# Expert rows fetched by indirect DMA and transposed on the tensor engine; seven experts' outputs stored as rows and added in pairs during the last expert

**Profile.** The page is one execution under the profiler, slowest core; times in us unless marked ns, Lnnn a source line. Parts: engine busy times, 40 slices in busy tenths (PEclk is TensorE's granted clock), DMA queues, the critical chain, the costliest instruction groups (busy, mean ns, idle before and its releaser), DMA issues.

```text
span 2201.5 us, 53357 instructions
## 1 busy us (share of the span) xinstructions
PE 2126.1 (97%) x24524; PEld 1537.2 (70%) x24524; DVE 733.9 (33%) x1610; ACT 415.4 (19%) x871; POOL 25.3 (1%) x49
## 2 busy tenths in 40 slices
PE   6999999999999999999999999999999999999987
PEld 4766667768999976676677666766666566666655
DVE  4343454535766443543454421010101010000113
ACT  2411442111000023213522111011111011011112
POOL 0000000000000000000000000000000000000000
PEclk9999999999999999999999999999999999999999
DMA  6222222233334443122222328989898988989850
GB/s 246 96 78 79 87 88 80 92 124 131 135 134 151 138 148 126 68 80 88 96 71 98 115 96 317 393 308 387 320 365 338 353 343 341 354 322 382 318 224 24
DMA packets 64326, 425.68 MB, mean 193 GB/s; under 512 B 7648, under 2 KB 9952, under 8 KB 20192
## 3 DMA queue, kind: packets, MB, share of 16 engines
q1 hardware_dynamic: 59936, 408.58, 50.1%
q0 software_dynamic: 3472, 12.89, 1.5%
q10 hardware_dynamic: 688, 0.72, 0.1%
HBM read 414.58 MB, written 7.58 MB: 192 GB/s over the span
## 4 chain that ended last, share of the span: by engine, by line
PE 92%; DVE 4%; ACT 1%; issue 1%; DMA 1%; POOL 0%; DVEq 0%; SPq 0%; ACTq 0%
PE PJ L606 27%; PE Q L1190 17%; PE Q L1123 7%; PE Q L1218 6%; PE Q L1219 5%; PE PJ L1123 5%; PE Q L1191 4%; PE PJ L725 3%; PE Q L618 2%; PE Q L1167 2%; PE Q L1236 2%; PE Q L591 1%; PE Q L631 1%; PE Q L613 1%; PE PJ L1199 1%
## 5 line engine op out<-in xcount | busy, mean ns | idle before, releaser
L606 PE MATMUL PJ<-u,ring 128*128 128x320 f32 x2112 | 599.3, 438 | 11.4 <-ACT mix L1451 6.8
L606 PEld LDWEIGHTS PJ<-u,ring 128*128 128x128 f32 x2112 | 398.3, 191 | 184.0 <-issue 19.4
L1190 PE MATMUL Q<-ring,mix 128*32 128x256 f32 (+1 forms) x4224 | 289.9, 361 | 1.1 <-ACT mix L1676 0.9
L1191 PE MATMUL Q<-mix 128*32 128x256 f32 (+1 forms) x1344 | 281.0, 362 | 0.0
L1190 PEld LDWEIGHTS Q<-ring,mix 128*32 128x32 f32 x4224 | 170.2, 110 | 73.8 <-issue 9.2
L2428 DVE TENSOR_TENSOR mix<-mix,Q 128x256 f32<-128x256 f32 (+1 forms) x72 | 28.7, 399 | 576.4 <-PE Q L1191 351.1
L1191 PE MATMUL Q<-ring,mix 128*32 128x256 f32 (+1 forms) x960 | 197.7, 361 | 0.0
L1190 PE MATMUL Q<-mix 128*32 128x256 f32 (+1 forms) x2688 | 189.5, 363 | 0.0
L1191 PEld LDWEIGHTS Q<-mix 128*32 128x32 f32 x1344 | 142.9, 109 | 11.0
L1190 PEld LDWEIGHTS Q<-mix 128*32 128x32 f32 x2688 | 107.5, 109 | 59.6 <-issue 9.1
L1218 PE MATMUL Q<-mix 128*32 128x256 f32 x1728 | 129.7, 379 | 0.0
(11 more groups left out here) (459 smaller groups left out, 2773.5 us busy)
## 6 DMA issues: line engine op xcount, KB each, us to landing
ring<-in_slabs_dram SPq DMA_DIRECT2D x122, 1024.0 KB, 4.9
ring<-in_xslabs_dram SPq DMA_DIRECT2D x110, 1024.0 KB, 7.2
mix<-in_xslabs_dram SPq DMA_DIRECT2D x106, 1024.0 KB, 7.3
ring<-in_xslabs_dram SPq DMA_DIRECT2D x38, 768.0 KB, 5.6
mix<-in_xslabs_dram SPq DMA_DIRECT2D x26, 768.0 KB, 6.1
sts<-in_st_ssd_dram POOLq DMA_DIRECT2D x2, 1024.0 KB, 8.8
out_ssd_s_dram<-sts POOLq DMA_DIRECT2D x2, 1024.0 KB, 4.1
cst<-in_cst_dram SPq DMA_DIRECT2D x1, 1678.0 KB, 14.8
```

What stands on the lines that cost most here:

```text
L606: last = mmul(out, w[:, k - k0, j * 128:(j + 1) * 128], rhs[:, k, :], start=(start and k == k0), stop=(stop and k == k1 - 1))
L1190: mmul(out[TW * t:TW * t + TW, :], xg[:, k, TW * t:TW * t + TW], wa[:, k, :], start=(k == 0), stop=(k == KT - 1))
L1191: last = mmul(out[3 * TW:, :], xg[:, k, TW * a:TW * a + TW], wb[:, k, :], start=(k == 0), stop=(k == KT - 1))
```

**Old kernel.**

- time, median of 3: 2203.77 us (2203.23 to 2204.98)
- span of the profiled execution: 2201.5 us
- TensorE busy: 2126.1 us (97%)
- TensorE weight load busy: 1537.2 us (70%)
- VectorE / ScalarE / GpSimd busy: 733.9 / 415.4 / 25.3 us
- DMA: 425.68 MB, mean 193 GB/s
- HBM read / written: 414.58 / 7.58 MB
- first to last matmul of an expert's gate and up (from the trace): 1334.3 to 2095.0 us

**Reference program.**

```python
D_MODEL = 1024
...
N_EXPERTS = 8
TOP_K = 2
...
def swiglu(x, wg, wu, wd):
    return (jax.nn.silu(x @ wg) * (x @ wu)) @ wd

def moe_swiglu(x, w_router, wg, wu, wd):
    logits = (x @ w_router).astype(F32)
    top_v, top_i = lax.top_k(logits, TOP_K)
    top_w = jax.nn.softmax(top_v, axis=-1)
    combine = jnp.einsum('blk,blke->ble', top_w, jax.nn.one_hot(top_i, N_EXPERTS, dtype=F32)).astype(x.dtype)
    y = jnp.zeros_like(x)
    for e in range(N_EXPERTS):
        y = y + combine[..., e:e + 1] * swiglu(x, wg[e], wu[e], wd[e])
    return y
...
        else:
            h = h + moe_swiglu(u, prm['w_router'][j], prm['w_ex_gate'][j], prm['w_ex_up'][j], prm['w_ex_down'][j])
```

**Modification.** Routing now also computes, for each token and each of its two experts, a row number. The token rows `utok` are stored to DRAM (`rows_d`), token numbers are scattered by six indirect DMAs into a table of slots, and the table is read back. For experts 2 to 8 one indirect DMA fetches 96 rows into `xrow`, and eight transposes (`rows_turn`) take the place of the 24 matmuls of `gather`. The outputs `yg` of experts 1 to 7 are stored as rows to `back_d`; their `sel_turn`, `scatter` and `add_y` are gone. During the last expert, for each of three token tiles, two indirect DMAs fetch each token's two rows, VectorE weighs and adds them, eight transposes turn them (`pair_turn`), and VectorE adds them to `h`; a pick that fell on expert 8 reads a row of zeros. Expert 8 alone goes through `sel_turn` and `scatter` after its down projection, and `down` of the last expert waits for the pair additions. The second pass for crowded experts is kept as it was.

```diff
@@ -178,6 +180,15 @@
         lbt = sb("lbt", [128, 8, 2])
         lbv = sb("lbv", [128, DEPTH, 2, 2])
         ridx = sb("ridx", [128, 3, 8], U32)
+        tok_id = sb("tok_id", [128, 3], U32)
+        put_row = sb("put_row", [128, 3, 2], U32)
+        get_row = sb("get_row", [128, 3, 2], U32)
+        slot_tok = sb("slot_tok", [128, NE], U32)
+        blank = sb("blank", [128, 8])
+        blank_id = sb("blank_id", [128, N_SLOT // 128], U32)
+        rows_d = nc.dram_tensor("rows_scratch", [T + 1, DM], F32, kind="Internal").ap()
+        slot_d = nc.dram_tensor("slot_scratch", [T * NE, 1], U32, kind="Internal").ap()
+        back_d = nc.dram_tensor("back_scratch", [N_SLOT + 1, DM], F32, kind="Internal").ap()
 
         at = [0]
 
@@ -332,9 +343,19 @@
         yg = xpart(DM)
         RK = xpart(3 * NE * (GROUPS + 1)).rearrange("p (t c) -> p t c", t=3)
         CB = xpart(3 * NE * (GROUPS + 1)).rearrange("p (t c) -> p t c", t=3)
-        rt = xpart(3 * 64).rearrange("p (t c) -> p t c", t=3)
+        rt = xpart(3 * 112).rearrange("p (t c) -> p t c", t=3)
+        xrow = xpart(DM)
         warm = sb("warm", [128, 1])
         flag = sb("flag", [128, 1], mybir.dt.int32)
+        blank_set, blank_out, tok_set = sem("blank_set"), sem("blank_out"), sem("tok_set")
+        rows_out, put_done, slot_in = sem("rows_out"), sem("put_done"), sem("slot_in")
+        xrow_in, back_out = sem("xrow_in"), sem("back_out")
+        pair_in = [sem(f"pair_in{i}") for i in range(2)]
+        pair_mul, pair_sum, pair_turned, pair_add = sem("pair_mul"), sem("pair_sum"), sem("pair_turned"), sem("pair_add")
+
+        uf, bf = u[:, :, :].rearrange("p k t -> p (k t)"), BR[:, :, :, :].rearrange("p a q t -> p (a q t)")
+        pair = [(a[:, 0:DM], a[:, DM:2 * DM]) for a in (uf, bf)]
+
         X_NAMES = ("selw", "sel", "selt_pe", "selt", "xg_pe", "xg", "silu", "hid", "hidt_pe", "hidt", "yg", "scat", "hadd",
                    "slab_done")
         main = {n: sem("x_" + n) for n in X_NAMES}
@@ -569,6 +590,55 @@
 
                 pool.wait_ge(*ml_dve.at(l, "br"))
                 pool.dma_start(pt, pT[l]).then_inc(ple_in, 16)
+                if l == 0:
+
+                    pool.wait_ge(blank_set, 2)
+                    pool.dma_start(rows_d[T:T + 1, :].rearrange("a (p c) -> (a p) c", p=128), blank[:]).then_inc(blank_out, 16)
+                    pool.dma_start(back_d[N_SLOT:N_SLOT + 1, :].rearrange("a (p c) -> (a p) c", p=128), blank[:]).then_inc(blank_out, 16)
+                    pool.dma_start(slot_d[0:N_SLOT, :].rearrange("(p s) a -> p (s a)", p=128), blank_id[:]).then_inc(blank_out, 16)
+                    pool.wait_ge(blank_out, 48)
+                    pool.dma_start(back_d[0:N_SLOT, :].rearrange("(p e) c -> e p c", e=NE)[NE - 1],
+                                   back_d[N_SLOT:N_SLOT + 1, :].to_broadcast([CAP, DM])).then_inc(blank_out, 16)
+
+            pool.wait_ge(*rt_act.at(0, "utok1"))
+            pool.dma_start(rows_d[0:256, :].rearrange("(t p) c -> p t c", p=128), utok[:, 0:2, :]).then_inc(rows_out, 16)
+            pool.wait_ge(*rt_act.at(0, "utok2"))
+            pool.dma_start(rows_d[256:T, :], utok[0:T - 256, 2, :]).then_inc(rows_out, 16)
+            pool.wait_ge(blank_out, 64)
+            pool.wait_ge(tok_set, 1)
+            pool.wait_ge(*rt_dve.at(0, "put"))
+            for t, (t0, t1) in enumerate(TT):
+                for c in range(2):
+                    pool.indirect_dma_start(slot_d[:, :], bass.IndirectOffsetOnAxis(ap=put_row[0:t1 - t0, t, c:c + 1], axis=0),
+                                            tok_id[0:t1 - t0, t:t + 1], None).then_inc(put_done, 16)
+            pool.wait_ge(put_done, 16 * 6)
+            pool.dma_start(slot_tok[0:CAP, :], slot_d[0:N_SLOT, :].rearrange("(p e) a -> p (e a)", e=NE)).then_inc(slot_in, 16)
+            pool.wait_ge(slot_in, 16)
+            pool.wait_ge(rows_out, 32)
+
+            def fetch(e):
+
+                if e > 1:
+                    pool.wait_ge(main["xg_pe"], e + 1)
+                pool.indirect_dma_start(xrow[0:CAP, :], None, rows_d[:, :],
+                                        bass.IndirectOffsetOnAxis(ap=slot_tok[0:CAP, e:e + 1], axis=0)).then_inc(xrow_in, 16)
+
+            fetch(1)
+            for e in range(NE - 1):
+                if e + 2 < NE:
+                    fetch(e + 2)
+                pool.wait_ge(main["yg"], e + 2)
+                pool.dma_start(back_d[0:N_SLOT, :].rearrange("(p e) c -> e p c", e=NE)[e], yg[0:CAP, :]).then_inc(back_out, 16)
+            pool.wait_ge(back_out, 16 * (NE - 1))
+            pool.wait_ge(*rt_dve.at(0, "get"))
+            for t, (t0, t1) in enumerate(TT):
+                if t == 2:
+                    pool.wait_ge(pair_turned, 1)
+                for c in range(2):
+                    pool.indirect_dma_start(pair[t % 2][c][0:t1 - t0, :], None, back_d[:, :],
+                                            bass.IndirectOffsetOnAxis(ap=get_row[0:t1 - t0, t, c:c + 1], axis=0)).then_inc(pair_in[t % 2], 16)
+            pool.wait_ge(pair_in[0], 64)
+            pool.wait_ge(pair_in[1], 32)
             pool.wait_ge(out_sem, 16 * N_OUTS[0])
 
         N_CONSTS = 16
@@ -1200,9 +1270,35 @@
                     w = 128 if s < 2 else 64
                     nc.tensor.transpose(PJ[0:w, bank, 128:256], hidr[:, bank, 128:128 + w], ID).then_inc(x["hidt_pe"], 1)
 
+                def rows_turn(e, bank):
+
+                    pe.wait_ge(xrow_in, 16 * e)
+                    for k in range(KT):
+                        last = nc.tensor.transpose((Q0, Q1)[bank][:, k // 4, (k % 4) * CAP:(k % 4 + 1) * CAP],
+                                                   xrow[0:CAP, k * 128:(k + 1) * 128], ID[0:CAP, 0:CAP])
+                    last.then_inc(main["xg_pe"], 1)
+
+                def pair_turn(t):
+
+                    w = TT[t][1] - TT[t][0]
+                    if t == 0:
+                        pe.wait_ge(main["yg"], NE)
+                    else:
+                        pe.wait_ge(pair_add, t)
+                    pe.wait_ge(pair_sum, t + 1)
+                    for k in range(KT):
+                        last = nc.tensor.transpose(Q2[:, k // 4, (k % 4) * 128:(k % 4) * 128 + w],
+                                                   pair[t % 2][0][0:w, k * 128:(k + 1) * 128], ID[0:w, 0:w])
+                    last.then_inc(pair_turned, 1)
+
                 def down(x, e, c0, bank):
 
-                    pe.wait_ge(x["hadd"], e * KT + c0 * KT)
+                    if x is over:
+                        pe.wait_ge(x["hadd"], e * KT + c0 * KT)
+                    elif e == NE - 1:
+                        pe.wait_ge(pair_add, len(TT))
+                    else:
+                        pe.wait_ge(x["yg"], e + 1)
                     pe.wait_ge(x["hidt"], e * RND + (c0 * RND + RND - 1))
                     Y = [Q2[:, 0, 0:256], Q2[:, 1, 0:256], (Q0, Q1)[bank][:, 0, 0:256]]
                     for d in range(FT // 2):
@@ -1259,20 +1355,17 @@
                             half_round(main, e, 1, r, 0, bank)
                             if r:
                                 hid_turn(main, e, 1, r - 1, 1 - bank)
-                            if e and r == 1:
-                                sel_turn(main, e - 1, 1)
-                            if e and r and r % 2 == 0:
-                                scatter(main, e - 1, 1, r - 2)
-                                scatter(main, e - 1, 1, r - 1)
+                            if e == NE - 1 and r in PAIR_ROUNDS:
+                                pair_turn(PAIR_ROUNDS.index(r))
                             half_round(main, e, 1, r, 1, bank)
                         if e < NE - 1:
                             pe.wait_ge(main["hid"], e * RND + RND + RND - 1)
-                            gather(main, e + 1, 1, 1 - bank)
+                            rows_turn(e + 1, 1 - bank)
                         hid_turn(main, e, 1, RND - 1, bank)
                         down(main, e, 1, bank)
-                    sel_turn(main, NE - 1, 1)
+                    sel_turn(main, 0, 1, NE)
                     for t in range(KT):
-                        scatter(main, NE - 1, 1, t)
+                        scatter(main, 0, 1, t)
                     return over_flag
 
                 def expert_over(e, c0):
@@ -1728,13 +1821,13 @@
                             silu(main, e, 1, r, bank)
                             if r:
                                 take_hid(main, e, 1, r - 1, 1 - bank)
-                            if e and r == 1:
-                                take_sel(main, e - 1, 1)
                         if e < NE - 1:
                             take_xg(main, e + 1, 1, 1 - bank)
                         take_hid(main, e, 1, RND - 1, bank)
+                        if e:
+                            act.wait_ge(back_out, 16 * e)
                         take_y(main, e, 1, bank)
-                    take_sel(main, NE - 1, 1)
+                    take_sel(main, 0, 1)
```

(74 more changed lines are left out.)

**After the run.** Faster: a run takes 2.6% less time than it did.

| | before | after |
|---|---|---|
| time, median of 4 each | 2204.38 us (2203.23 to 2209.79) | 2148.28 us (2142.73 to 2151.47) |
| ratio | | 0.9737, 95% interval 0.9724 to 0.9751 |
| span of the profiled execution | 2201.5 us | 2149.3 us |
| TensorE busy | 2126.1 us | 2070.7 us |
| DMA moved | 425.68 MB | 435.48 MB |

A forecast was written before the change was run, and what follows sets the result against it. TensorE was taken to bound the expert stage: 39 + 37 + 5 - 11 = 70 us saved gives 2134 us. With 5 to 15 us given back to DMA, the forecast was 2146 us, range 2130 to 2172 us.

The forecast's parts named there:

- Gather: Steps between experts: seven gathers of 5.6 us go, 39 us; each row turn of eight transposes adds about 1.1 us.
- Scatter: Expert rounds: seven scatters of 5.3 us go, 37 us, and seven selection transposes, about 5 us; expert 8's scatter stays.
- Pair turns: Last expert: three pair turns and seven row turns cost 11 us; a few us of wait possible at the first pair.
- 5 to 15 us given back to DMA: Expert stage: the bound passes partly to DMA, TensorE waits for slabs, 5 to 15 us of the 70 are lost.
- Routing and slot table: Routing and start of the stage: slot tables and routing additions are small beside expert 1's rounds.
- The way to the other side: Slab stream: small-row indirect transfers hold it at 347 GB/s, the added 9.4 MB cost 27 us, 2231 us; slower: 0.05.

**Why the prediction was right, and where its sum was not.**

The forecast of 2146 us held (2148.28 us), and the main mechanism with it: TensorE bounds the expert stage before and after, so every matmul taken out shortens the kernel by the time that it took in the stream. **The main cause is the removed gather and scatter work, 9.1 us for each step from one expert to the next** (100.4 to 91.3 us): 4.7 us where eight transposes took the place of 24 matmuls (5.74 to 1.03 us), and 4.4 us net in the gate and up rounds, which lost the selection transposes and the scatters (66.14 to 61.74 us on average, waits included). With the fetched rows alone the kernel took 2177.31 us and with the stored outputs alone 2176.38 us, beside 2206.11 us before: 28.8 and 29.7 us, about what both save together (56.1 us).

The forecast added up 70 us saved on TensorE and let DMA take 5 to 15 us of them back. Its terms, one by one (a slab is a piece of 1024 or 768 KB of an expert's weights; rounds that neither scatter nor wait take 61.4 us):

- **Gather.** Forecast 5.6 us for a gather, 1.1 us for a row turn; measured 5.74 and 1.03. Seven times the difference is 33.0 us, where the forecast has 31.5. Right.
- **Scatter, the term that was mis-sized.** The forecast took 42.1 us of busy time over 8 experts, 5.3 us, and 0.7 us for the selection transposes: 42 us for seven. What each cost in the stream is 66.14 - 61.4 = 4.7 us, 33 us for seven: 9 us too much. The busy time held the scatter of expert 8, which runs alone after the last down projection, partly at half clock (7.46 us by the timeline before), and a group's busy time runs on under the first of the next matmuls; the chain of waits gives 4 x 1.08 = 4.3 us.
- **Pair turns.** Forecast 1.1 us each, 3.3 us in all, and a few us of wait possible at the first, in the fourth round of expert 8. With expert slabs a quarter lighter expert 8's rounds took 64.74 us without a wait for the pair, 3.3 us above 61.4: right. With whole slabs they took 67.01 us, 2.3 us more, of which 1.6 us are a wait for the first pair; the chain from store to sum takes 24 us. Written four times in a row, the stores made it a wait of 19 us and the kernel 18.5 us slower.
- **5 to 15 us given back to DMA: the step that failed.** It was drawn from a ceiling of 393 to 401 GB/s, read in stretches with a share of 1.0, against which all bytes of the stage were set. That was no ceiling: the kernel before itself moved 422 GB/s from 1330 to 1350 us, and with 14.2 MB more to carry DMA ran at 410 GB/s for 510 us, which made the periods 0.7 us longer and the kernel 2154.69 us, some 6 us more. With expert slabs a quarter lighter the time stayed (2148.02 us); in the trace the rounds of experts 2 to 7 lost 2.0 us of waits and those of expert 8 the 2.3 us above. So 4.3 us go back to DMA load in these rounds, half of them at the fetch of the pairs.
- **Routing and slot table, called small.** 4 to 5 us are lost in expert 1 when its gather runs at full clock (rounds of 66.2 to 66.5 us for 61.7 to 62.2 without a table): around the six indirect stores of four-byte entries DMA moves 242 GB/s for 20 us, where it moved 422 before. Moved 28 us later, the low rate moved along and expert 1's rounds still took 64.0 us.
- **The way to the other side.** That small indirect transfers would hold the slab stream at 347 GB/s all through, for 2231 us, did not come: with a fetch of 96 rows for every expert DMA moved 391 to 396 GB/s. Only the stores of four-byte entries slowed it, once.
- **Ahead of the stage.** The profiled execution after lost 7.4 us before the first round, and TensorE's clock accounts for it. It stood at half for 13.6 us ahead of expert 1's gather in the kernel before, and for 24.0 us after. In all eight profiles the start of that gather goes with this time: 1327.5 to 1328.0 us with 13.6 us, 1329.2 and 1329.6 us with 20.4, 1330.8 and 1332.0 us with 24, 1333.2 us with 27.2. Two of the runs with 13.6 us have the routing additions or a part of them, so these cost nothing visible there. The half-clock stretch over the gather (9.66 us for 6.47) let the slabs be in time: 61.64 us of rounds. Where the clock was full, the gather took 6.47 us and the rounds 66.2 to 66.5. The two sums, 71.3 and about 72.9 us, are close.
- **What stays open.** Executions of the changed kernel with mean clocks of 0.988 and 0.993 took 2151.47 and 2142.73 us, and those of the kernel before with the same clocks, in another comparison, 2211.97 and 2203.65 us, so about 9 us go with the clock, with or without the change. By these two pairs of single executions the difference at like clocks is 61 us, some 5 us more than the medians show; no profile shows the fastest one. Why the clock falls in one execution and not in the next was not tried.

So the rounds, turns and gathers alone would have saved some 64 us rather than 70 (an estimate: the 59.9 us of the stage and the 4.3 us of waits), and DMA took back 4.3 us in the later rounds and 4 to 5 us, or a gather at half clock, at the start. That some 9 us went back, within the 5 to 15 us of the forecast, is in part luck: half of it came from a table that the forecast called small, and none from the ceiling that it named. The forecast was closer than its reasons.

**What to carry to other kernels.**

Size a removed instruction by what it takes in the chain of waits, or by the step from one loop iteration to the next, and not by the busy time of its group over all calls: the busy time of the scatters held records that overlap with the next matmuls and a call that ran at half clock, and made 4.7 us into 6. A DMA share near 1.0 with a queue that is kept full is no proof of a bound: look whether the consumer ever stops, and make the transfers lighter or heavier to find the knee, without lengthening a chain that somebody waits for. When matmuls are replaced by transfers, look for the place where many small entries go through the same engines as the weight stream, and for the first consumer that needs the fetched rows.

**What the runs showed of the hardware.**

- Loads of 768 to 1024 KB with fetched and stored rows of 4 KB beside them ran at 410 GB/s on average over 510 us on this single core. The Trainium skill ("DMA: Bandwidth & Descriptors", Bandwidth, Where 436 GB/s comes from) says that for transfers between HBM and SBUF the HBM side binds at about 358 GB/s; the trace does not agree. The figure of 425 GB/s for a load of 16 MB on one core alone, which the Trainium skill has on the same page (Bandwidth, Measured, where about 358 GB/s is put down to both cores of a pair streaming), does agree: the best stretches of 10 us here show 422 to 425.
- Six indirect stores of 128 or 64 entries of four bytes took 8.3 to 10.0 us each to land, and from the first of them until the table was read back DMA moved 242 GB/s at a share of 0.91. The Trainium skill ("DMA: Bandwidth & Descriptors", Specifications) asks for at least 512 bytes for line rate, since smaller ones are read, modified and written; the low rate agrees, but no run here separates that from the cost of a descriptor.
- In three runs TensorE stood idle for 2.6 to 2.9 us in the second round of expert 1, and in each the granted clock went to half 0.8 to 1.2 us after it went on and stayed there for 3.4 us. In the run that moved the slot table 28 us later it stood idle for no more than 0.35 us at a time in the rounds of expert 1, and the clock stayed full: the two costs came together.
- The same store of 96 rows of 4 KB landed in 8.8 us beside whole slabs (417 GB/s moved by DMA around it) and in 3.3 us beside slabs a quarter lighter (331 GB/s).
